# Branch projections as three products of split parts, and the block gates placed inside dense units

**Trace summary.** The page is one execution under the profiler, slowest core; times in us unless marked ns, Lnnn a source line. Parts: engine busy times, 40 slices in busy tenths (PEclk is TensorE's granted clock), DMA queues, the critical chain, the costliest instruction groups (busy, mean ns, idle before and its releaser), DMA issues.

```text
span 1874.1 us, 23170 instructions
## 1 busy us (share of the span) xinstructions
PE 1753.4 (94%) x9618; PEld 1502.0 (80%) x9618; DVE 1075.3 (57%) x1347; ACT 881.6 (47%) x981; POOL 132.1 (7%) x81
## 2 busy tenths in 40 slices
PE   7999899899888877999999899999999999996998
PEld 5998789799677665977799887888888888874998
DVE  4786534656244344212344477887887888885433
ACT  4433334555545555200133356775665667663332
POOL 0001006554000000000000000000000000000000
PEclk6999899899989998999999899999999999998999
DMA  7444445465432423263465578998998999994440
GB/s 230 118 130 125 136 126 156 127 179 137 143 113 91 145 90 90 102 227 118 135 152 135 168 260 290 365 367 297 340 341 288 340 339 350 341 312 139 113 117 29
DMA packets 386344, 365.51 MB, mean 195 GB/s; under 512 B 18436, under 2 KB 361652, under 8 KB 384120
## 3 DMA queue, kind: packets, MB, share of 16 engines
q1 hardware_dynamic: 382136, 345.07, 59.1%
q0 software_dynamic: 4096, 18.88, 2.8%
HBM read 353.19 MB, written 10.72 MB: 194 GB/s over the span
## 4 chain that ended last, share of the span: by engine, by line
PE 88%; DVE 5%; ACT 4%; DMA 1%; issue 1%; SPq 0%; POOL 0%; DVEq 0%; ACTq 0%
PE psum L1676 28%; PE psum L818 19%; PE psum L831 9%; PE psum L1663 7%; PE psum L893 6%; PE psum L780 2%; PE psum L1848 2%; PE psum L801 2%; PE psum L1870 2%; PE psum L1845 1%; PE psum L886 1%; ACT weights_high L1961 1%; ACT arena L2124 1%; PE psum L1624 1%; PE psum L1593 1%
## 5 line engine op out<-in xcount | busy, mean ns | idle before, releaser
L1081 DVE TENSOR_TENSOR weights_low<-arena,weights_high 128x2048 fp32r<-128x2048 f32 x192 | 439.3, 2292 | 96.7 <-ACT weights_high L936 96.4
L1676 PE MATMUL psum<-input_high,weights_high 128*128 128x320 f32 x1264 | 412.1, 326 | 60.7 <-ACT arena L2026 45.5
L936 ACT ACTIVATE weights_high<-arena 128x2048 fp32r<-128x2048 f32 x192 | 367.5, 1914 | 107.3 <-PE psum L831 57.5
L1676 PE MATMUL psum<-input_low,weights_high 128*128 128x320 f32 x1264 | 399.3, 316 | 0.0
L1676 PE MATMUL psum<-input_high,weights_low 128*128 128x320 f32 x1264 | 398.5, 315 | 0.0
L1676 PEld LDWEIGHTS psum<-input_high,weights_high 128*128 128x128 f32 x1264 | 245.5, 194 | 75.6 <-ACT arena L2026 49.8
L1676 PEld LDWEIGHTS psum<-input_low,weights_high 128*128 128x128 f32 x1264 | 246.1, 195 | 1.0
L1676 PEld LDWEIGHTS psum<-input_high,weights_low 128*128 128x128 f32 x1264 | 245.4, 194 | 0.1
L818 PE MATMUL psum<-weights_high,gathered_high 128*128 128x512 f32 x512 | 212.9, 416 | 1.3 <-DVE weights_low L1081 1.3
L818 PE MATMUL psum<-weights_low,gathered_high 128*128 128x512 f32 x512 | 201.9, 394 | 0.0
L818 PE MATMUL psum<-weights_high,gathered_low 128*128 128x512 f32 x512 | 201.8, 394 | 0.0
(11 more groups left out here) (346 smaller groups left out, 2234.5 us busy)
## 6 DMA issues: line engine op xcount, KB each, us to landing
arena<-in_w SPq DMA_DIRECT2D x384, 512.0 KB, 5.6
arena<-in_w_in SPq DMA_DIRECT2D x64, 1024.0 KB, 5.7
arena<-in_w_out SPq DMA_DIRECT2D x16, 1024.0 KB, 5.9
arena<-in_w_ple_gate SPq DMA_DIRECT2D x16, 1024.0 KB, 7.1
arena<-in_w_br_attn SPq DMA_DIRECT2D x8, 1024.0 KB, 5.4
arena<-in_w_br_rnn SPq DMA_DIRECT2D x8, 1024.0 KB, 5.3
branch_spill<-arena SPq DMA_DIRECT2D x14, 320.0 KB, 6.0
x_spill<-arena SPq DMA_DIRECT2D x1, 2560.0 KB, 12.2
```

The source lines that it names most:

```text
L936: nc.scalar.activation(stage[m % STG][0][:], mslots[m % MRING], ACT.Identity).then_inc(s["high"], 1)
L1081: v.tensor_tensor(lo[:], mslots[m % MRING], hi[:].bitcast(F32), ALU.subtract).then_inc(s["split"], 1)
L1676: last = mm(acc[0:m, 0:T], x[:, P * k:P * k + m], y[:], start=(k == 0 and n == 0), stop=(k == KD - 1 and n == 2))
```

**Timings so far.**

| | before |
|---|---|
| median of 3 runs | 1869.91 us (1868.18 to 1875.3) |
| the profiled execution's own time | 1875.92 us |
| its span | 1874.1 us |
| TensorE matmul busy | 1753.4 us (94%) |
| VectorE busy / ScalarE busy | 1075.3 us (57%) / 881.6 us (47%) |
| TensorE's share of the chain that ended last | 88% |
| plain fp32 branch matmuls (L1663) | 512 records, 432 ns median, starting from 787.7 to 926.1 us |
| split matmuls with 320 columns (L1676) | 1264 records of each of the three products, 326, 316 and 315 ns mean |
| single `ga` and `gx` matmuls | L1655 |
| ScalarE's sigmoid of `gx` | L2026, eight times, with a table load of 1.28 us ahead of each |

**Task.**

```python
def _rglru_branch(xr, gr, conv_prev, h_prev, conv_w, conv_b, w_a, b_a, w_x, b_x, lam):
    xc = conv_b + sum(xpad[:, j:j + t] * conv_w[j] for j in range(CONV_W))
    xb = xc.reshape(b, t, N_RNN_BLOCKS, RNN_BLOCK)
    r = jax.nn.sigmoid(jnp.einsum('btni,nij->btnj', xb, w_a).reshape(b, t, D_RNN) + b_a)
    i = jax.nn.sigmoid(jnp.einsum('btni,nij->btnj', xb, w_x).reshape(b, t, D_RNN) + b_x)
    log_a = -LRU_C * r.astype(f32) * jax.nn.softplus(-lam.astype(f32))
    a = jnp.exp(log_a)
    u = jnp.sqrt(-jnp.expm1(2.0 * log_a)) * (i * xc).astype(f32)
    # h = a_t * h + u_t over the tokens, giving hs
    return hs * jax.nn.gelu(gr), conv_new, h_last.astype(xr.dtype)

# in the layer (D_MODEL 2048, D_RNN and ATTN_W 1024):
xr, gr, q, k, v, qi, ki, wi, gm_r, gm_a = jnp.split(h @ w_in, offs, axis=-1)
mixed = jax.nn.sigmoid(gm_r) * (rnn @ w_br_rnn) + jax.nn.sigmoid(gm_a) * (attn @ w_br_attn)
x = x + mixed @ w_out
```

**Modification.** The branch weights become tiles like the others (split by ScalarE and VectorE), the attention output and the recurrent branch's output are split into high and low parts (8 chunks each), and a branch chunk is three fp32r products in place of one fp32 product. The `ga` and `gx` units move in the list: `gx` of a chunk now comes two chunks of `xr` later, and both are issued after the first half of the dense unit that follows them, in the bank of the dense unit before. The first split is issued one step earlier, and the residual is read back in two parts, later than before.

```diff
     for c in range(CR):
+        if c >= 2:
+            unit("gx", c - 2, [])
         unit("xr", c, [load("w_in", O_XR + P * c, P)])
-        unit("gr", c, [load("w_in", O_GR + P * c, P)])
         if c:
             unit("ga", c - 1, [])
-            unit("gx", c - 1, [])
-    unit("ga", CR - 1, [])
-    unit("gx", CR - 1, [])
+        unit("gr", c, [load("w_in", O_GR + P * c, P)])
+    unit("gx", CR - 2, [])
     for j in range(KD - KEPT, KD):
         unit("gmr", j, [load("w_in", O_GMR + P * j, P)])
+        if j == KD - KEPT:
+            unit("ga", CR - 1, [])
+        if j == KD - KEPT + 1:
+            unit("gx", CR - 1, [])
...
     for n in range(first, last):
         fill.append(("split", n))
-        if units[n][0] not in ("ga", "gx"):
-            fill.append(("half", n))
+        if units[n][0] in ("ga", "gx"):
+            inside.append(("unit", n))
+            continue
+        fill.append(("half", n))
+        fill += inside
+        inside = []
         fill.append(("unit", n))
...
+    steps.append(fill.pop(0))
     for qt in range(2):
...
+    steps.append(("attn_split", 0))
     return steps + fill
...
+def bank_plan(units):
+
+    banks, uses, long_bank, used = [], [], 1, [0, 0]
+    for kind, _, _ in units:
+        if kind not in ("ga", "gx"):
+            long_bank = 1 - long_bank
+        b = long_bank
+        used[b] += 1
+        banks.append(b)
+        uses.append(used[b])
+    return banks, uses
...
-    tiles = [n for n, (what, _) in enumerate(loads) if what[0] not in ("w_br_rnn", "w_br_attn")]
+    tiles = list(range(len(loads)))
...
-                if loads[n][1] == first_bra + 11:
+                spilled_x = x_spill.rearrange("p (k t) -> p k t", k=KD)
+                if loads[n][1] == first_brr + 3:
                     sp.wait_ge(spill_in, 48)
-                    sp.dma_start(XT, x_spill.rearrange("p (k t) -> p k t", k=KD)).then_inc(spill_in, 16)
+                    sp.wait_ge(acc_ready, first_brr)
+                    sp.dma_start(XT[:, 0:CR, :], spilled_x[:, 0:CR, :]).then_inc(spill_in, 16)
+                if loads[n][1] == first_out + 2:
+                    sp.wait_ge(spill_in, 64)
+                    sp.wait_ge(acc_ready, first_out)
+                    sp.dma_start(XT[:, CR:KD, :], spilled_x[:, CR:KD, :]).then_inc(spill_in, 16)
...
                 elif kind in ("brr", "bra"):
-                    pe.wait_ge(wfull[ls[0] % RING], 16 * (ls[0] // RING + 1))
-                    if kind == "brr":
-                        pe.wait_ge(lru_done, CR)
-                    w = slots[ls[0] % RING].rearrange("p (k c) -> p k c", k=8)[:, :, P * (i % 2):P * (i % 2 + 1)]
+                    t = tile_at[ls[0]]
+                    parts, counted = (attn_parts, KD) if kind == "bra" else (rnn_parts, KD + CR)
                     for k in range(8):
-                        last = mm(acc[:, 0:T], w[:, k, :], (rnnT if kind == "brr" else qT)[:, k, :], start=(k == 0),
-                                  stop=(k == 7))
+                        if i == 0:
+                            pe.wait_ge(in_split, counted + k + 1)
+                        if i % 2 == 0 and k % 4 == 0:
+                            pe.wait_ge(tile_split, 2 * t + k // 4 + 1)
+                        c = 2 * P * k + P * (i % 2)
+                        for n, (x, y) in enumerate(parts3(stage[t % 2], parts[k])):
+                            last = mm(acc[:, 0:T], x[:, c:c + P], y[:], start=(k == 0 and n == 0),
+                                      stop=(k == 7 and n == 2))
...
+            def attn_split(_):
+                act.wait_ge(sa_out, NB)
+                act.wait_ge(sa_vmm, NB)
+                for k in range(CR):
+                    nc.scalar.activation(attn_parts[k][0][:], qT[:, k, :], ACT.Identity).then_inc(in_high, 1)
...
                 highs(u)
+                if u < first_bra + CR:
+                    k = u - first_bra
+                    act.wait_ge(lru_done, CR)
+                    nc.scalar.activation(rnn_parts[k][0][:], rnnT[:, k, :], ACT.Identity).then_inc(in_high, 1)
                 evac(u)
...
+            def parts_low(src, parts, counted, k):
+                dve.wait_ge(in_high, counted + k + 1)
+                hi, lo = parts[k]
+                v.tensor_tensor(lo[:], src[:, k, :], hi[:].bitcast(F32), ALU.subtract).then_inc(in_split, 1)
```

More of the change, by code:

```diff
@@ L186, in schedule @@
     last = next(i for i, u in enumerate(units) if u[0] == "bra")
-    fill, steps = [], []
+    fill, steps, inside = [], [], []
     for n in range(first, last):
         fill.append(("split", n))
-        if units[n][0] not in ("ga", "gx"):
-            fill.append(("half", n))
+        if units[n][0] in ("ga", "gx"):
[4 more added lines that the diff above has]
+        inside = []
         fill.append(("unit", n))
@@ L346, in build_program @@
     first_out = unit_at[("out", 0)]
+    bank_of, use_of = bank_plan(units)
     ropes = [("q", i) for i in range(8)] + [("k", 0), ("k", 1)] + [("qi", i) for i in range(4)] + [("ki", 0)]
@@ L428, in build_program @@
         qiz = take(NB * 64).rearrange("p (b r) -> p b r", b=NB)
+        rnnT_at = top[0]
         rnnT = take(CR * T).rearrange("p (c t) -> p c t", c=CR)
+        qT_at = top[0]
         qT = take(8 * T).rearrange("p (k t) -> p k t", k=8)
@@ L451, in build_program @@
         gate_ring, gates_kept = rnnT, qiT
+        attn_parts = [[nc.alloc_sbuf_tensor_at(f"attn_{w}_{k}", [P, T], F32R, offset=base + 4 * (a + T * k))
+                       for w, a in (("high", shared), ("low", qT_at))] for k in range(CR)]
+        rnn_parts = [[nc.alloc_sbuf_tensor_at(f"rnn_{w}_{k}", [P, T], F32R, offset=base + 4 * (a + T * k))
+                      for w, a in (("high", shared + CR * T), ("low", rnnT_at))] for k in range(CR)]
         gates_late = arena[:, kT_at:kT_at + (SPILLED - BACK) * T].rearrange("p (k t) -> p k t", k=SPILLED - BACK)
@@ L532, in build_program @@
         std3 = fl[:, 28:31].rearrange("p (t a) -> p t a", a=1)
-        even_out = (first_out + KD - 2) % 2
+        even_out = bank_of[first_out + KD - 2]
         after_slot = between_slots()
@@ L616, in freed @@
         def freed(u):
-            return acc_free[u % 2], u // 2 + 1
+            return acc_free[bank_of[u]], use_of[u]
         def tokens(ap, b):
@@ L890, in second_pe @@
                     if j == 0:
-                        pe.wait_ge(in_split, 2 * KD + k + 1)
+                        pe.wait_ge(in_split, 3 * KD + k + 1)
                     for n, (x, y) in enumerate(parts3(stage[j % 2], parts_in[k])):
@@ L1422, in weight @@
                 s = slots[n % RING]
-                if n >= RING and n - RING in tile_at:
+                if n >= RING:
                     sp.wait_ge(tile_split, 2 * tile_at[n - RING] + 2)
-                elif n >= RING:
-                    sp.wait_ge(acc_ready, loads[n - RING][1] + 1)
                 if what[0] == "w_in":
@@ L1636, in unit @@
                     ks = range(KD // 2 if u in opened else 0, KD)
-                if ks[0] == 0 and u >= 2:
-                    pe.wait_ge(acc_free[u % 2], u // 2)
-                acc = bank(u % 2)
+                if ks[0] == 0 and use_of[u] > 1:
+                    pe.wait_ge(acc_free[bank_of[u]], use_of[u] - 1)
+                acc = bank(bank_of[u])
                 if kind == "v":
@@ L1673, in unit @@
                         if u == first_out:
-                            pe.wait_ge(in_split, KD + k + 1)
+                            pe.wait_ge(in_split, 2 * KD + k + 1)
                         for n, (x, y) in enumerate(parts3(stage[t % 2], parts_in[k])):
@@ L1984, in evac @@
                 act.wait_ge(acc_ready, u + 1)
-                free = acc_free[u % 2]
+                free = acc_free[bank_of[u]]
                 if kind in ("q", "k", "qi", "ki"):
@@ L2145, in sa_p @@
                 nc.scalar.activation(probT[0:NS, 1024:1152], bank(4)[0:NS, 0:P], ACT.Identity).then_inc(sa_pT, 1)
-            todo = {"split": highs, "si_t": si_t, "si_s": si_s, "pa_l": pa_l, "pa_t": pa_t, "sa_t": sa_t, "sa_l": sa_l,
+            def attn_split(_):
[3 more added lines that the diff above has]
+                    nc.scalar.activation(attn_parts[k][0][:], qT[:, k, :], ACT.Identity).then_inc(in_high, 1)
+            todo = {"attn_split": attn_split, "split": highs, "si_t": si_t, "si_s": si_s, "pa_l": pa_l, "pa_t": pa_t, "sa_t": sa_t, "sa_l": sa_l,
                     "sa_p": sa_p,
@@ L2275, in input_low @@
             def input_low(n, k):
-                dve.wait_ge(in_high, KD * n + k + 1)
+                dve.wait_ge(in_high, KD * (n + 1) + k + 1)
                 hi, lo = parts_in[k]
@@ L2564, in evac @@
                         dve.wait_ge(spill_in, 16)
-                    v.tensor_tensor(gate("gma", i), bank(u % 2, T), gate("gma", i), ALU.mult).then_inc(free, 1)
+                    v.tensor_tensor(gate("gma", i), acc[:, 0:T], gate("gma", i), ALU.mult).then_inc(free, 1)
                 elif kind == "brr":
@@ L2570, in evac @@
```

(15 more changed lines are left out.)

**Estimate beforehand.** The prediction took TensorE to bound the kernel in both places the change touches. Its terms summed as 1870 - 26 - 49 - 14 - 4 + 15 = 1792 us, with a range of 1768 to 1826 us.

**Outcome.** Change in run time: -1.5%.

The kernel after took 1847.87 us (median of 4 runs, 1847.45 to 1849.29) against 1869.56 us before (median of 4, 1868.18 to 1875.3), 21.7 us less by these medians. The ratio of after to before on record is 0.9851, with a 95% interval of 0.9824 to 0.9878, a larger gain than these medians give (0.9884). In the later sessions the kernel before had medians of 1875.73 and 1876.58 us, and the profiled spans differ by 28.2 us. By these measures the gain is between 22 and 28 us. The forecast was 1792 us.

A forecast was written before the change was run, and what follows sets the result against it.

The forecast's parts named there:

- the split products: In the branch units, three fp32r products replace each plain one, 0.440 against 0.541 us; 26 us less over 256 chunks.
- the term for new waits: In the shrunken gate stretch, ScalarE and VectorE work interleaved with the sampled attention was expected to add 15 us of waits.
- 49 of the 51 us: In the gate stretch, TensorE's waits for the sigmoid of gx (45.5 and 5.4 us) were to go, 49 us gained.
- The clock's recovery: After gate waits, matmuls start 0.267 us apart for about 3 to 5 us; eight recoveries, 14 us, counted as gained.
- Earlier splits and borders: Splitting early and at the borders of stretches was said to give perhaps another 4 us.
- The added splits "off the path": Added splits, about 2 us on ScalarE and 2.4 us on VectorE per tile serving 14 us of matmuls, were to cost nothing.

**Why the prediction was wrong.**

**The main cause.** The forecast was 1792 us and the kernel took 1847.87 us, because taking away TensorE's wait for the sigmoid of `gx` (50.9 us) gained almost nothing; what the change did gain came mostly from the split products. A second wait of the same length appeared: the transposes of the sampled softmax now waited 51.6 us (2.7 us before) for a normalisation that VectorE runs behind the gain of `gx`, its part of the recurrence. In one round of the kernel after, the exp of the logits ends at 580.9 us and the normalisation starts only at 592.89 us, after ScalarE's sigmoid, tanh, table load and exp and VectorE's 3.7 us of gain. Moving the normalisation ahead of the gain, and nothing else, brought that wait down to 4.2 us and the kernel to 1821.21 us. The same move in the kernel before changed nothing (ratio 0.9992), as there the wait for the sigmoid stood ahead and hid VectorE's delay. With the gates moved as in the change and nothing else, the kernel before became 4.7 us faster (ratio 0.9970, 0.9952 to 0.9987) and its transposes waited the same 51.6 us; with the first split a step earlier as well it became 11.5 us faster. The Trainium skill, in "PSUM — Partial Sum Buffer", section "Engine vs sequencer instructions", says that the queues of ScalarE and VectorE are strictly first in, first out. The trace agrees: VectorE idles 2.93 us ahead of the gain, while the normalisation behind it has had its input for 5 us and more.

**The step that failed** is the term for new waits. The prediction took 49 of the 51 us as gone and set against them "15 us of new waits" in the sampled attention. The old wait did go, but the new ones came to 52 us: 51.6 us at the transposes and 3.3 us at a gate, less the 2.7 us that the transposes had waited before. These 37 us too few, and the 14 us counted for the clock that did not come, make 51 of the 56 us between forecast and result. The prediction named the right place for the new waits, the chain from logits to softmax to transposes, but it did not follow VectorE's queue through one round. In the kernel before, six of the eight rounds had no wait at the transposes, although TensorE had just lost 6.4 us to the gate. In the round read for this, the normalisation ended at 598.66 us and the transposes started at 599.76 us, so the slack was 1.1 us. Without the 6.4 us of wait and about 1.6 us of low clock behind it (some 13 matmuls 0.267 us apart instead of 0.147 us) the transposes had to wait some 7 us (an estimate, 6.4 + 1.6 - 1.1 us); 7.4 us were measured, in six rounds, and 6.3 us in a seventh. That could be read from the trace before.

**The split products** were right. The forecast was 26 us, from one fp32 product at 0.541 us against three fp32r products at 0.147 us each. The branch units went from 138.4 to 114.3 us, and with the products alone to 113.3 us; that kernel took 1850.41 us, ratio 0.9847, as much as the whole change brought (0.9851). To take the 0.31 us of a record as the price of a product would have given a loss here. The Trainium skill, in "FP8 and Floating Point Precision", section "TensorE Precision Notes", has true fp32 as four passes through the array. The trace comes near that: 0.541 us is 3.7 times the 0.147 us between two fp32r matmuls of the same size.

**The clock's recovery**, 14 us, did not come. TensorE's busy time in the stretch from the first sampled transposes to the first branch unit is 249.3 us before, 252.2 us after and 263.6 us with the normalisation moved ahead, for the same matmuls; the mean granted clock is 0.90 in all three. After the change long waits were still there, so there was nothing to recover; with most of them gone the clock fell all the same.

**Earlier splits and borders**, 4 us, came out at that size or above: in the profiled executions the 5.2 us wait for the first low part is gone and the first sampled transposes start 7.3 us earlier, and the `out` units take 4.2 us less. The first split alone, moved earlier in the kernel before, gained 4.8 us (ratio 0.9977, 0.9954 to 0.9999).

**The added splits "off the path"** were so for the weight tiles. The prediction set about 2 us on ScalarE and 2.4 us on VectorE against 14 us of matmuls a tile; a tile serves about 7 us (16 of them in 114.3 us), and VectorE is still busy for only 69 of these 114 us. They were not quite off it for the attention output. Its eight high parts, 3.0 us, stand in ScalarE's queue ahead of a gate's sigmoid, for which TensorE then waits 3.3 us. The stretch took 306.4 us after, and 300.5 and 300.6 us in the two runs with the gates placed as in the change but no attention split; with that split and the gates placed as before it took 301.8 us. That the two together make the 4.7 us by which the stretch grew is argued from those traces; no run took the split alone out of the kernel after.

**What to carry to other kernels.**

Before a wait is counted as a gain, follow the next wait on the same engine: if it is released by a chain that started before the first one, its slack is the most that can be gained. In-order queues couple chains that have nothing to do with each other, so when work of one chain is moved, look at what stands behind it in the queues of the other engines, and move the short step that TensorE needs ahead of the long one that it does not. For matmuls take the distance between starts, not the duration of a record.

**What the runs showed of the hardware.**

The clock falls without a long wait. With the normalisation moved ahead, TensorE's longest wait in the sampled rounds is 2.1 us, yet seven of its eight rounds still have a stretch at half clock. These windows are from that kernel. The columns are start, end and length in us, then busy us and instructions of TensorE's matmuls, its weight loads, VectorE, ScalarE and GpSimd, then the granted clock, the DMA share and GB/s:

```profile
578.00:583.00 5.00, 4.48 (x32) 4.22 (x31) 3.22 (x4) 4.93 (x6) 0.00 (x0) 1.00 0.15 32
583.00:588.00 5.00, 3.80 (x27) 3.53 (x25) 3.87 (x7) 3.48 (x8) 0.00 (x0) 1.00 0.66 181
588.00:593.00 5.00, 4.08 (x25) 3.84 (x25) 4.76 (x14) 2.77 (x5) 0.00 (x0) 0.77 0.01 3
593.00:598.00 5.00, 5.00 (x22) 4.65 (x22) 2.77 (x6) 1.06 (x2) 0.94 (x1) 0.50 0.36 97
598.00:603.00 5.00, 5.00 (x25) 4.63 (x24) 0.00 (x0) 4.09 (x5) 0.94 (x1) 0.71 1.08 374
```

TensorE is busy 3.80 of 5 us and then 4.08 of 5 us; nearly all of that idle time is one wait of 2.1 us that ends at 588.92 us. After that the clock is 0.50, its level of 1.2 GHz, while TensorE is busy all of the time. What made it fall is not shown. The same part of a round after the change, where a wait of 7.4 us stands:

```profile
589.00:594.00 5.00, 0.07 (x1) 0.07 (x1) 4.75 (x9) 2.32 (x6) 0.00 (x0) 0.68 0.46 122
594.00:599.00 5.00, 5.00 (x25) 4.96 (x26) 4.75 (x14) 2.85 (x5) 0.00 (x0) 0.64 0.00 0
599.00:604.00 5.00, 5.00 (x42) 4.87 (x41) 2.00 (x2) 0.28 (x1) 0.00 (x0) 1.00 0.38 99
```

Here part of the low clock falls into idle time, where it costs nothing. Removing 36.2 us of waits therefore shortened the stretch by 24.8 us only: the low clock moved from idle time onto matmuls, 11.3 us more busy time for the same work. In windows of 1 us the clock is mostly at its lower level for some 58 us of the stretch in either kernel, but TensorE is busy for 36 us of them after the change and for 58 us with the normalisation moved. The largest growth shows in one group: the 256 matmuls of the probabilities with the values are busy for 42.7 us instead of 31.1 us.
